# Thirteen more load buffers for expert weights, and a later transpose of the experts' inner values

### What does this kernel compute?

```python
def expert(x, w_gate, w_up, w_down):              # x: 256 x 1024, all f32
    hid = silu(x @ w_gate) * (x @ w_up)           # 1024 x 256 each
    return hid @ w_down                           # 256 x 1024

# per layer, for 4 groups of 8 experts; a token's weight for an expert is its
# softmax share, zero for all but two experts of its own group
y = sum(weight[:, e:e+1] * expert(x, w_gate[e], w_up[e], w_down[e]) for e in range(32))
x = layer_norm(alpha * x + y)
```

### What was edited?

Two parts. First, free room of the arena behind the expert layers' own buffers becomes thirteen more raw weight buffers, used only by expert loads; each load takes the buffer whose last load is oldest (other loads choose among the five). Second, the transposes of expert e's inner values, and the two copies that round them and subtract (ScalarE and VectorE), move from behind the down products of e-1 to behind the first quarter of the gate and up products of e+1; the last expert's stay where they were.

```diff
--- before.py
+++ after.py
@@ -248,7 +248,7 @@
                            w[i * HK * P:(i + 1) * HK * P, c0:c0 + cn].rearrange("(k p) n -> p k n", p=P), (HK, cn))
 
     def weight_of(tile):
-        return weights[load_at[tile] % WEIGHTS]
+        return weights[slot_of[load_at[tile]]]
 
     def parts_of(tile):
         s = splits[tile_at[tile] % SPLITS]
@@ -463,6 +463,22 @@
     me.gathered_w, me.gathered_y = room([2, N_EXP]), [room([D]) for _ in range(2)]
     me.silu = [room([NT, MOE_HID]) for _ in range(2)]
     me.hid = [room([NT, MOE_HID]) for _ in range(2)]
+
+
+    slots_at = room.top
+    weights += [arena[:, a:a + UNIT] for a in range(slots_at, ROOM - UNIT + 1, UNIT)]
+    slot_of, slot_before = {}, {}
+
+    def deal_slots():
+
+        dealt = [(-1, s) for s in range(len(weights))]
+        for i, (tile, _, _) in enumerate(loads):
+            open_to = dealt if tile[0] in ("moe_gu", "moe_down") else [x for x in dealt if x[1] < WEIGHTS]
+            before, slot = min(open_to)
+            slot_of[i], slot_before[i] = slot, before if before >= 0 else None
+            dealt[slot] = (i, slot)
+
+    deal_slots()
     me.parts = [tuple(rounded[:, j * 2 * SEQ:(j + 1) * 2 * SEQ] for j in (2 * i, 2 * i + 1)) for i in range(2)]
 
     def windows(e):
@@ -908,6 +924,8 @@
                         used = [("split_used", tile)] if w == windows(e)[-1] else []
                         if filled or used:
                             said.then_inc(*T.mark(*(filled + used)))
+                    if q == 0 and e >= 1:
+                        turn_hidden(e - 1)
 
             def turn_hidden(e):
                 b = 2 + e % 2
@@ -953,10 +971,10 @@
             for e in range(N_EXP + 1):
                 if e < N_EXP:
                     gate_up(e)
+                else:
+                    turn_hidden(e - 1)
                 if e >= 1:
                     down(e - 1)
-                if e < N_EXP:
-                    turn_hidden(e)
                 if e == 2:
                     claim(3, name, "weights")
                     tensor.wait_ge(*after("weights", layer))
@@ -1682,12 +1700,23 @@
                             psum[4 + j][:, :].rearrange("p (k t) -> p k t", t=SEQ), ("read", name, "gather", j),
                             "cols_hi", name, "gather", j)
 
+            def hidden_lo(e):
+                hi, lo = (hidden_view(part, e) for part in me.parts[e % 2])
+                n = len(windows(e)) * P
+                vector.wait_ge(*after("hidden_hi", name, e))
+                then().tensor_tensor(lo, psum[2 + e % 2][:, 0:2 * n].rearrange("p (j t) -> p j t", j=2), hi.bitcast(F32),
+                                     ALU.subtract).then_inc(*V.mark(("read", name, "turned", e), ("hidden", name, e)))
+
             used = 1
             for e in range(N_EXP + 1):
+                if e == N_EXP:
+                    hidden_lo(e - 1)
                 if e < N_EXP:
                     for q in range(KD // 2):
                         feed(name, used)
                         used += 1
+                        if q == 1 and e >= 1:
+                            hidden_lo(e - 1)
                     if e == 0:
                         token_weights()
                     if e == MOE_E:
@@ -1703,12 +1732,6 @@
                     for j in range(2):
                         feed(name, used)
                         used += 1
-                if e < N_EXP:
-                    hi, lo = (hidden_view(part, e) for part in me.parts[e % 2])
-                    n = len(windows(e)) * P
-                    vector.wait_ge(*after("hidden_hi", name, e))
-                    then().tensor_tensor(lo, psum[2 + e % 2][:, 0:2 * n].rearrange("p (j t) -> p j t", j=2), hi.bitcast(F32),
-                                         ALU.subtract).then_inc(*V.mark(("read", name, "turned", e), ("hidden", name, e)))
                 if e == 0:
                     keep_gathered()
                 if e == 2:
@@ -2451,12 +2474,22 @@
             scalar.wait_ge(*after("group_logits", layer))
             scalar.activation(me.ge, me.ge, ACT.Exp).then_inc(*S.mark(("group_exp", layer)))
             mods(f"{name} b")
+            def hidden_hi(e):
+                n = len(windows(e)) * P
+                scalar.wait_ge(*after("filled", name, "turned", e))
+                scalar.activation(hidden_view(me.parts[e % 2][0], e), psum[2 + e % 2][:, 0:2 * n].rearrange("p (j t) -> p j t", j=2),
+                                  ACT.Copy).then_inc(*S.mark(("hidden_hi", name, e)))
+
             used = 1
             for e in range(N_EXP + 1):
+                if e == N_EXP:
+                    hidden_hi(e - 1)
                 if e < N_EXP:
                     for q in range(KD // 2):
                         feed(name, used)
                         used += 1
+                        if q == 1 and e >= 1:
+                            hidden_hi(e - 1)
                     if e == 0:
                         scalar.wait_ge(*after("second_logit", layer))
                         scalar.activation(me.p2, me.p2, ACT.Exp).then_inc(*S.mark(("second_exp", layer)))
@@ -2468,11 +2501,6 @@
                     for j in range(2):
                         feed(name, used)
                         used += 1
-                if e < N_EXP:
-                    n = len(windows(e)) * P
-                    scalar.wait_ge(*after("filled", name, "turned", e))
-                    scalar.activation(hidden_view(me.parts[e % 2][0], e), psum[2 + e % 2][:, 0:2 * n].rearrange("p (j t) -> p j t", j=2),
-                                      ACT.Copy).then_inc(*S.mark(("hidden_hi", name, e)))
                 if e == 0:
                     for j in range(KD // 2):
                         scalar.wait_ge(*after("filled", name, "gather", j))
@@ -2889,14 +2917,15 @@
                 find_groups(tile[1])
             if tile[0] == "v":
                 read_back(tile[1], tile[2])
-            if i >= WEIGHTS:
-                old, _, was_split = loads[i - WEIGHTS]
+            slot = slot_of[i]
+            if slot_before[i] is not None:
+                old, _, was_split = loads[slot_before[i]]
                 sync.wait_ge(*after("split" if was_split else "weight_used", old))
             for source, place in moves:
-                said = events.note(f"weight_loaded{i % WEIGHTS}", 16, ("loaded", tile))
+                said = events.note(f"weight_loaded{slot}", 16, ("loaded", tile))
                 if tile[0] in ("moe_gu", "moe_down"):
                     source = None if isinstance(sync, Counting) else source(groups)
-                sync.dma_start(place(weights[i % WEIGHTS]), source).then_inc(said[0], 16)
+                sync.dma_start(place(weights[slot]), source).then_inc(said[0], 16)
         said = events.note("stored", 16)
         sync.wait_ge(*after("final"))
         sync.dma_start(out.rearrange("b (t p) d -> p (b t) d", p=P), x_rows[:]).then_inc(said[0], 16)
```

### What did one profiled run look like?

One profiled execution on the slowest core, in us unless ns is written; L12 is line 12 of the kernel. 1 busy time (PEld: TensorE's weight loads), 2 busy tenths in 40 slices (PEclk: granted clock), 3 DMA queues, 4 the chain that ended last, 5 costly groups with the idle time before them and its releaser, 6 DMA issues.

```text
span 4170.3 us, 54345 instructions
## 1 busy us (share of the span) xinstructions
PE 3748.8 (90%) x20193; PEld 3092.9 (74%) x20193; DVE 2941.4 (71%) x4781; ACT 1713.1 (41%) x2499; POOL 582.8 (14%) x574
## 2 busy tenths in 40 slices
PE   7799998888799879689999998999978699999997
PEld 4568776436687665579999996787767699997776
DVE  3446874123568877549999987899987599956665
ACT  2235762122357622323344462333332345654443
POOL 0000000000000017001222223444415000110000
PEclk9799998877899989899999999999989899999999
DMA  5356984431569820125778789999941266778784
GB/s 185 102 191 210 328 317 131 157 101 57 162 212 331 308 75 3 32 80 173 233 248 276 246 328 356 375 388 389 390 169 34 86 210 231 253 252 277 264 276 167
DMA packets 377799, 897.02 MB, mean 215 GB/s; under 512 B 32928, under 2 KB 172752, under 8 KB 372160
## 3 DMA queue, kind: packets, MB, share of 16 engines
q1 hardware_dynamic: 319424, 664.65, 47.1%
q0 software_dynamic: 54944, 224.81, 15.0%
q10 hardware_dynamic: 3168, 4.07, 0.3%
HBM read 808.49 MB, written 84.93 MB: 214 GB/s over the span
## 4 chain that ended last, share of the span: by engine, by line
PE 54%; DVE 29%; DMA 9%; ACT 5%; issue 3%; ACTq 0%; DVEq 0%; SPq 0%; POOLq 0%
PE bank L687 41%; DVE split_lo L1375 11%; PE bank L790 5%; DMA weight<-in_moe_gate_up 4%; DMA weight<-in_peer_v 4%; ACT split_hi L2329 3%; PE bank L1158 2%; PE bank L744 2%; DVE arena L2193 1%; DVE arena L2085 1%; PE bank L753 1%; DVE rounded L2249 1%; DVE arena L2079 1%; DVE arena L2081 1%; DVE arena L2159 1%
## 5 line engine op out<-in xcount | busy, mean ns | idle before, releaser
L1375 DVE TENSOR_TENSOR split_lo<-weight,split_hi 128x1024 fp32r<-128x1024 f32 x1002 | 1206.7, 1216 | 479.0 <-ACT split_hi L2329 475.4
L2329 ACT ACTIVATE split_hi<-weight 128x1024 fp32r<-128x1024 f32 x1002 | 1048.7, 1054 | 818.3 <-PE bank L687 628.6
L687 PE MATMUL bank<-split_hi,rounded 128*128 128x512 f32 x3200 | 1032.4, 397 | 34.7 <-DVE rounded L2249 28.5
L687 PE MATMUL bank<-x_cols_hi,split_hi 128*128 128x256 f32 (+2 forms) x2400 | 767.0, 320 | 28.9 <-DVE x_cols_lo L1885 10.4
L687 PEld LDWEIGHTS bank<-split_hi,rounded 128*128 128x128 f32 x3200 | 605.9, 189 | 205.3 <-DVE rounded L2249 71.4
L687 PE MATMUL bank<-x_cols_lo,split_hi 128*128 128x256 f32 (+2 forms) x2400 | 756.7, 315 | 0.0
L687 PE MATMUL bank<-x_cols_hi,split_lo 128*128 128x256 f32 (+2 forms) x2400 | 755.6, 315 | 0.0
L687 PE MATMUL bank<-split_lo,rounded 128*128 128x512 f32 x1600 | 627.8, 392 | 0.0
L687 PEld LDWEIGHTS bank<-x_cols_hi,split_hi 128*128 128x128 f32 x2400 | 466.2, 194 | 39.1 <-DVE x_cols_lo L1885 11.0
L687 PE MATMUL bank<-split_hi,x_cols_hi 128*128 128x512 f32 (+4 forms) x1296 | 454.3, 351 | 23.8 <-DVE x_cols_lo L1885 10.9
L687 PEld LDWEIGHTS bank<-x_cols_lo,split_hi 128*128 128x128 f32 x2400 | 465.6, 194 | 5.5 <-issue 0.2
(11 more groups left out here) (342 smaller groups left out, 3961.6 us busy)
## 6 DMA issues: line engine op xcount, KB each, us to landing
weight<-in_moe_gate_up SPq DMA_DIRECT2D x256, 512.0 KB, 4.8
weight<-in_peer_u_t SPq DMA_DIRECT2D x256, 512.0 KB, 4.1
weight<-in_peer_v SPq DMA_DIRECT2D x256, 512.0 KB, 7.1
weight<-in_moe_w_down SPq DMA_DIRECT2D x128, 512.0 KB, 5.1
weight<-in_w_mod SPq DMA_DIRECT2D x96, 512.0 KB, 4.5
act_both<-arena POOLq DMA_DIRECT2D x64, 384.0 KB, 5.8
weights_both<-arena POOLq DMA_DIRECT2D x24, 1024.0 KB, 8.5
arena<-weights_both SPq DMA_DIRECT2D x16, 1536.0 KB, 17.7
```

What stands on the lines that cost most here:

```text
L687: said = tensor.matmul(o, lhsT, rhs, start=(first and i == 0), stop=(last and i == len(pairs) - 1))
L1375: vector.tensor_tensor(lo, w, hi.bitcast(F32), ALU.subtract).then_inc(*V.mark(("split", tile)))
L2329: scalar.activation(parts_of(tile)[0], shaped(weight_of(tile), tiles[i][1]), ACT.Copy).then_inc(*S.mark(("split_hi", tile)))
```

### What were the times without the change?

| what | value |
|---|---|
| median of 3 runs | 4170.0 us (4166.98 to 4172.22) |
| profiled execution | 4171.65 us, span 4170.3 us |
| TensorE busy | 3748.8 us (90%) |
| VectorE busy | 2941.4 us (71%) |
| ScalarE busy | 1713.1 us (41%) |
| DMA | 897.02 MB, mean 215 GB/s |
| split on VectorE | 1002 times, mean 1216 ns |
| split on ScalarE | 1002 times, mean 1054 ns |
| loads of gate and up | 256 of 512 KB, median 4.8 us to landing |
| loads of down | 128 of 512 KB, median 5.1 us to landing |

### What happened to the run time?

New time over old: 0.9905, so faster.

The kernel takes 4131.0 us against 4171.0 us, medians of four runs each: 40 us less, a ratio of 0.9905 with a 95% interval of 0.989 to 0.9921. The profiled execution has a span of 4132.6 us, 37.7 us less than before.

What follows compares the result with a forecast made beforehand. A five-tile loop of load, split, release was taken to bound each expert layer's last 24 experts, with TensorE's own work remaining. Savings of 19 us and 14 us sum to 33 us, giving 4137 us, range 4127 to 4153 us.

Steps and rivals of the forecast that it cites:

- What bounds the stretch: Last 24 experts of each expert layer: a five-tile loop of load, split, release binds; the first eight, TensorE-bound, gain nothing.
- the loads run ahead during the first eight experts: Expert layers: thirteen more tiles let loads run ahead during the two-window experts and break the five-tile loop.
- the later transposes give the inner values time: One-window experts: inner values get one more quarter of products, about 1.4 us, before TensorE needs them.
- The time of an expert once the loop is broken: First layer's 23 one-window experts: 8.6 us of TensorE work each, 8.75 us with jitter, against 9.79 us before.
- 5 us for scatters and the places where the marks stand: First layer's stretch: 5 us added to 23 x 8.75 us, giving 206 us against 225 us, 19 us less.
- The second layer: Its one-window experts: idles a little less, 15.4 against 17.2 us, so 14 us less.
- VectorE nearly binds: First layer's one-window experts: VectorE is busy 192.87 of 230 us, about 8.2 us an expert.
- The way to a slower kernel: Expert layers: VectorE's splits delay low parts; down products wait 0.6 us more per expert, ending near 4180 us; slower 0.03.

### Why was the prediction right, and where a term was off?

The prediction was 4137 us with a range of 4127 to 4153 us; 4131 us was measured. The main cause of the outcome is the number of raw buffers for expert weights. With one more than before, and nothing else changed but the dealing of loads that goes with it, the kernel took 4128.05 us, 0.9904 of before, the same as the whole change within the intervals. So the time came out in the range although most of the change was not needed for it; the time alone could not tell the parts apart.

- **What bounds the stretch: right.** The prediction said that a loop of load, split and release through five buffers sets the pace of the last 24 experts of each layer, and that the first eight gain nothing. From the product that makes the inner values of the first of these 24 to that of the last (these two are the marks of what is called the stretch below) are 23 experts. They took, in the two layers: with four buffers 257 and 259 us, with five 225 and 219 us, with six 204 and 203 us, with eighteen 202 us in both, all with the transposes in their old place; with the late transposes, eight and eighteen buffers both gave 201 us. An expert has six weight tiles of 512 KB, so five buffers gave one tile each 1.61 us, and a buffer came round every 5 x 1.61 = 8.05 us. The same turn shared by six would give one tile each 1.34 us, and TensorE needs 8.43 / 6 = 1.41 us. So the sixth buffer brings nearly everything: 38.0 of the 41.2 us that all thirteen bring with the transposes in their old place. The first eight experts kept their 16.8 us each.

- **That the loads run ahead during the first eight experts: true, but not what won the time.** With three extra buffers instead of thirteen, a small part of that stock, and the late transposes, the kernel took 4133.22 us and the stretch 200.8 us, as with thirteen. The DMA engines could hold the pace by themselves as soon as enough loads were open.

- **That the later transposes give the inner values time: not needed.** Before the change TensorE waited 17.2 us in the first layer for the inner values. With the buffers alone and the transposes in their old place that wait fell to 1.0 us and the kernel took 4128.35 us. With the late transposes alone it took 4163.49 us, 0.2% less, and the wait reappeared in front of the down products (11.3 us). It was weights that came late, seen one step further on.

- **The time of an expert once the loop is broken: too long, and this is the term that was off.** The prediction took 8.6 us as TensorE's floor, from two pairs of transposes 8.78 us apart less a wait of 0.18 us, added jitter to 8.75 us, and 5 us for scatters and the places where the marks stand: 206 us a layer. Measured were 8.43 us an expert without jitter, and 200.85 us a layer, so about 7 us for the rest. The 0.32 us an expert is 7.4 us a layer. The distance between the transposes held more waiting than the 0.18 us that the idle column shows. In the kernel before:

```profile
608.22 0.39 PE L687 MATMUL bank<-split_lo,rounded 128*128 128x512 f32 x1
608.45 0.39 PE L687 MATMUL bank<-split_hi,rounded 128*128 128x512 f32 x1
609.02 0.41 PE L919 MATMUL bank<-ident,arena 128*128 128x128 f32 x2 [0.18 <-DVE arena L1699]
```

  Products there start 0.227 us apart, but the transposes start 0.57 us after the last one. Of the excess of 0.34 us, 0.18 us is shown as idle and 0.16 us lies under the end that the trace gives the last product, which is modelled. 8.78 less 0.34 is 8.44 us. Counting 36 products at 0.227 us and two transposes in 0.22 us would have given 8.4 us.

- **The second layer: its 14 us do not follow from the reason given.** The prediction scaled by the idle time, 15.4 against 17.2 us, which makes 17 us of the first layer's 19 us. 14 us is nearer to what that layer's own 219 us less 206 us would give. Measured were 18.5 us.

- **That VectorE nearly binds: right, and without a price.** In the stretch after, it is busy 179.53 of 190 us (94%), and TensorE 189.97. The way to a slower kernel that the prediction named, the down products waiting for the low parts because VectorE's splits are never starved, did not come: a wait in front of the down products showed with the late transposes alone, 11.3 us in the first layer, where the splits are still starved, and not once weights were at hand. Its stated end was also mis-added: 0.6 us for each of 64 experts is 38 us, which ends near 4208 us and not 4180 us.

- **What the stretch gained and the whole did not.** The stretch gained 42.8 us, the profiled execution 37.7 us, and the prediction has no term for such a difference. Most of it is not shown to come from the change. The first inner values stand at 267.98 us against 265.11 us before, but at 265.51 us with three extra buffers and the same late transposes; and what follows the last inner values of the second layer took 2726.4 us with thirteen extra buffers, 2730.0 us with three, and 2725.2 us before. So these parts move by some us between executions of nearly the same kernel. What does go with the late transposes is that they shift the marks: the first of the 23 intervals is 12.3 us in every profile that has them and 13.2 us in every other, and the first eight experts measure 0.4 to 0.5 us longer than before. With the buffers alone, where the marks do not shift, the stretch gained 41.2 us.

### What carries over to other kernels?

Where a chain of waits runs load, split, split, next load, and the engine that splits is the one that waits for loads, the number of buffers times the time of a tile is the mean turn of the loop: here 5 x 1.61 = 8.05 us. Divide it by the time that the busiest engine needs for a tile: 8.05 / 1.41 = 5.7, so five buffers starve the engine and six nearly cure it, and the twelve others added 3.2 us in the stretch and nothing that the times show. Take the mean and not one turn: in the chain of the kernel before, one buffer went from the start of its load to the end of its split in 6.7 us (498.88 to 505.59 us) and another in 8.8 us (514.12 to 522.88 us), and the first would have said that five are enough. The turn also moves with the depth, 7.5 us with four buffers, so the rule is an estimate. A wait for an intermediate result inside such a stretch is best priced after the loads are cured, since it may only be their echo. To find an engine's floor, count its instructions at their spacing in an unbroken run; a period with a short idle in it can be longer than the floor by more than the idle that is shown, here by 0.34 us where 0.18 us was shown.

### What did the runs show of the hardware?

A high DMA share did not mean that the DMA engines were the limit. Before, they were busy 0.90 of the time from 400 to 590 us at 322 GB/s; with one buffer more, 0.97 at 360 GB/s, with loads that still land in 5.3 to 5.4 us (5.2 to 5.3 us before). The window before:

```profile
400.00:590.00 190.00, 173.15 (x761) 136.82 (x759) 162.00 (x167) 134.58 (x159) 0.00 (x0) 1.00 0.90 322
```

With thirteen, two 40 us windows of the kernel after stand at a share of 1.00:

```profile
520.00:560.00 40.00, 40.00 (x182) 32.91 (x181) 37.69 (x39) 32.83 (x40) 0.00 (x0) 1.00 1.00 378
...
1240.00:1280.00 40.00, 40.00 (x185) 32.89 (x184) 37.86 (x39) 33.03 (x39) 0.00 (x0) 1.00 1.00 377
```

TensorE at 8.43 us an expert takes 6 x 0.524 MB / 8.43 us = 373 GB/s, so the next limit may be close behind. No run shows that 378 GB/s is a ceiling: single slices of 4.75 us in the kernel after moved up to 404 GB/s. The Trainium skill, HBM Reference, section Specifications (TRN2), gives about 358 GB/s as a core's share of its memory and says that a core streaming alone measures well above that; the trace agrees in that it lies above, at 378 GB/s on the one core in use.
